# Sample rows at fixed places, routing in three parts, logits from the transposed residual

### What is the reference?

```python
def rmsnorm(x, g):
    return x * lax.rsqrt(jnp.mean(x * x, axis=-1, keepdims=True) + EPS) * g

def hier_moe(xt, r_g, r_gb, r_e, r_eb, w_gate, w_up, w_down):   # xt: 1032 rows
    g_logits = xt @ r_g + r_gb                                  # 4 groups
    g_idx = argmax(g_logits); g_w = softmax(g_logits)[g_idx]
    e_sel = (einsum('nd,gde->nge', xt, r_e) + r_eb)[g_idx]      # 4 experts of that group
    top_v, top_i = lax.top_k(e_sel, 2)
    top_w = softmax(top_v) * g_w
    combine = sum(one_hot(g_idx * 4 + top_i, 16) * top_w)
    hid = silu(xt @ w_gate[e]) * (xt @ w_up[e])                 # 256 wide, 16 experts
    return sum_e(combine[e] * (hid @ w_down[e]))

x = x + mem_attend(rmsnorm(x, nmem), ...)
x = x + hier_moe(rmsnorm(x, nf), ...)
y = rmsnorm(x, norm_final)
```

### What was edited?

- Each shared step keeps 24 rows per expert for prompt rows and 8 fixed places for the sample rows; the capacity of an expert before overflow goes from 160 to 152 prompt rows. The lists of all other steps don't wait for the sample tile, and the row numbers of the sample rows are added to the shared lists later.
- Choice, ranks and lists are made in three parts: tiles 0 to 4, tiles 5 to 7, the sample tile.
- The residual is transposed instead of the normed row. The gain is multiplied into the logit weights beforehand, the factor of the norm is applied to the logits. The logit weights (32 columns, 20 used) are stationary, in four column groups; ScalarE copies the four partial sums and one further matmul adds them.
- Rank, list and field matmuls use fp32r operands; the routing weight is split into a high and a low part.
- The transfers of experts 0 and 1 are issued after the matmuls of tile 7, ahead of the write-out of tile 7, where they were issued after the matmuls of the sample tile.

```diff
-    CAP = P + EXTRA
+    CAP = P + EXTRA - DB
-    SPLIT_T = 6
+    SPLIT_T = 5
...
-        for t in range(1, TILES):
+        for t in range(1, TILES if stage == 1 else 2):
             if t >= 2:
                 seq.append(("tok", (stage, t, 0, KB)))
             seq += [("norm", stage * TILES + t), ("fwd", (stage, t - 1))]
-            if stage == 2 and t >= 2:
-                seq.append(("route", t - 2))
+        for t in range(2, NT if stage == 2 else 0):
+            seq.append(("tok", (stage, t, 0, HALF)))
+            if t == 2:
+                seq.append(("route", 0))
+            seq.append(("fwd", (stage, t - 1)))
+            if t == 2:
+                seq.append(("rsum", 0))
+            if t == NT - 1:
+                seq.append(("rank", 0))
+            seq += [("tok", (stage, t, HALF, KB - 2)), ("route", t - 1)]
+            if t == NT - 1:
+                seq.append(("places", 0))
+            seq += [("tok", (stage, t, KB - 2, KB)), ("rsum", t - 1), ("norm", stage * TILES + t)]
+            if t == SPLIT_T:
+                seq.append(("choose", 0))
+        if stage == 2:
+            t = NT
+            seq += [("tok", (stage, t, 0, 3)), ("fwd", (stage, t - 1)), ("tok", (stage, t, 3, 4)), ("route", t - 1),
+                    ("tok", (stage, t, 4, 5)), ("rsum", t - 1), ("choose", 1), ("ids", 0), ("tok", (stage, t, 5, KB)),
+                    ("rank", 1), ("places", 1), ("ids", 1), ("norm", stage * TILES + t), ("fwd", (stage, t)), ("route", t), ("rsum", t)]
...
-        HALVES = ((0, SPLIT_T), (SPLIT_T, TILES))
+        PARTS = ((0, SPLIT_T), (SPLIT_T, NT), (NT, TILES))
-        FW = OVER + 2 * COLUMNS
+        FW = OVER + 3 * COLUMNS
...
             sp.wait_ge(s["tok_done"], 2 * TILES)
-            load_expert(0)
-            load_expert(1)
             sp.dma_start(fgain, norm_final.partition_broadcast(P)).then_inc(s["gain_in"], 16)
...
             pool.wait_ge(s["l_ids"], 1)
-            for t in (3 * TILES - 1, 3 * TILES - 2):
-                wait_h_out(pool, t)
-                wait_x_out(pool, t)
+            for j in (3 * TILES - 2, 3 * TILES - 3):
+                wait_h_out(pool, j)
+                wait_x_out(pool, j)
...
             gather_x(0)
             gather_x(1)
+            pool.wait_ge(s["l_ids"], 2)
+            wait_h_out(pool, 3 * TILES - 1)
+            wait_x_out(pool, 3 * TILES - 1)
             gather_h(2)
             gather_h(3)
...
             gate_up(0, experts_of(0))
             transpose_rows(1)
-            fields()
-            hid_transpose(0)
+            pe_ids(pe, 2)
             for st in range(1, MAIN):
                 weights_here(st)
                 gate_up(st, experts_of(st))
+                if st == 1:
+                    fields()
+                    hid_transpose(0)
...
                     if stage == 2:
+                        if t == NT - 1:
+                            sp.wait_ge(s["tok_done"], TILES + NT)
+                            load_expert(sp, 0)
+                            load_expert(sp, 1)
                         sp.wait_ge(s["res_done"], TILES + t + 1)
                         sp.dma_start(drows(d_x2, t), xb[j % 2][0:rows[t], :]).then_inc(x_out[j % 2], 16)
...
                 for k in range(KB):
-                    ins = pe.matmul(G[t % 2][0:rows[t], 0, 0:20], h3T[j % 2][:, k, 0:rows[t]], rw[:, k, :],
-                                    start=(k == 0), stop=(k == KB - 1))
+                    g = k % (P // RG)
+                    ins = pe.matmul(G[0][g * RG:(g + 1) * RG, 0, 0:rows[t]], rw[:, k, :], h3T[j % 2][:, k, 0:rows[t]],
+                                    start=(k < P // RG), stop=(k + P // RG >= KB))
                 ins.then_inc(s["r_mm"], 1)
+            def router_sum(t):
+                pe.wait_ge(s["r_ev"], t + 1)
+                if t >= 1:
+                    pe.wait_ge(s["r_L"], t)
+                pe.matmul(G[1][0:rows[t], 0, 0:20], rT[:, t % 2, 0:rows[t]], rsel[:, :], start=True, stop=True).then_inc(s["r_sum"], 1)
...
-                    pe.wait_ge(s["h_done"], j + 1)
-                    forward(MB + j, hb[j % 2], rows[t])
+                    if stage == 2:
+                        pe.wait_ge(s["res_done"], TILES + t + 1)
+                        forward(MB + j, x_at(j), rows[t])
...
-                    v.tensor_tensor(L[0:rows[i], i, :], G[i % 2][0:rows[i], 0, 0:20], rb[0:rows[i], :], ALU.add).then_inc(s["r_L"], 1)
+                    v.scalar_tensor_tensor(L[0:rows[i], i, :], G[1][0:rows[i], 0, 0:20], ssum[0:rows[i], nseq[2 * TILES + i], 3:4],
+                                           rb[0:rows[i], :], ALU.mult, ALU.add).then_inc(s["r_L"], 1)
```

More of the change, by code:

```diff
@@ L61, in build @@
     SHARED = 2
-    SPLIT_T = 6
+    SPLIT_T = 5
     PAD = 1 << 14
+    TOKB = 1 << 11
+    assert COLS < TOKB
     WR = 6
@@ L297, in build @@
         ones = sb("ones", [P, P])
-        tri = sb("tri", [P, P])
+        tri = sb("tri", [P, P], F32R)
+        ones_r = sb("ones_r", [P, P], F32R)
         cmask_at = nc.sbuf_base
@@ L306, in build @@
         gup = sb("gup", [STACK, QB * P])
-        rw = sb("rw", [P, KB, 20])
+        RG = 32
+        rw = sb("rw", [P, KB, RG])
+        rsel = sb("rsel", [P, 20])
         rb = sb("rb", [P, 20])
+        gff = sb("gff", [P, KB])
         stT = sb("stT", [P, CB, 2 * DB])
@@ L372, in build @@
         so = region("S", 0, DH)
+        sps = region("S", DH, MEM, DB * MH)
         PT = 2 * P
@@ L553, in values_in, with take @@
             return vc_in[V_IN[b]], 16 * V_IN[0:b + 1].count(V_IN[b]) + (16 * MH if V_IN[b] < 2 else 0)
+        tabr = nc.alloc_sbuf_tensor_at("tabr", [P, 4 * KB * P], F32R, offset=act_at + 4 * 2 * KB * COLS)
         taken = [0]
-        def take(n):
+        def take(n, of=tabs):
             taken[0] += n
             assert taken[0] <= 4 * KB * P
-            return tabs[:, taken[0] - n:taken[0]]
+            return of[:, taken[0] - n:taken[0]]
         def t3(ap, a):
             return ap.rearrange("p (a b) -> p a b", a=a)
-        HALVES = ((0, SPLIT_T), (SPLIT_T, TILES))
@@ L563, in build @@
-        OH = [take(2 * (b - a) * NE).rearrange("p (c t e) -> p c t e", c=2, e=NE) for a, b in HALVES]
-        M = t3(take(TILES * NE), TILES)
-        Mp = t3(take(TILES * NE), TILES)
+        PARTS = ((0, SPLIT_T), (SPLIT_T, NT), (NT, TILES))
+        OH = [take(2 * (b - a) * NE).rearrange("p (c t e) -> p c t e", c=2, e=NE) for a, b in PARTS]
+        M = t3(take(TILES * NE, tabr), TILES)
+        Mp = t3(take(TILES * NE, tabr), TILES)
         sel = t3(take(TILES * NE), TILES)
         eq = t3(take(TILES * NE), TILES)
-        run = t3(take(TILES * NE), TILES)
@@ L569, in build @@
-        NA, NB = 2 * SPLIT_T, 2 * (TILES - SPLIT_T)
+        NA, NB, NC = 2 * SPLIT_T, 2 * (NT - SPLIT_T), 2 * (TILES - NT)
         pr_ = take(3 * NA * NE)
-        prodK = [t3(pr_, 3).rearrange("p f (i e) -> p f i e", e=NE), t3(pr_[:, 0:3 * NB * NE], 3).rearrange("p f (i e) -> p f i e", e=NE)]
+        run = t3(pr_[:, 0:TILES * NE], TILES)
+        prodK = [t3(pr_, 3).rearrange("p f (i e) -> p f i e", e=NE), t3(pr_[:, 0:3 * NB * NE], 3).rearrange("p f (i e) -> p f i e", e=NE),
+                 t3(pr_[:, 0:3 * NC * NE], 3).rearrange("p f (i e) -> p f i e", e=NE)]
@@ L572, in build @@
         prodR = [pr_[:, 0:NA * NE], pr_[:, 0:NB * NE]]
[L573 to L576, removed]
-        FW = OVER + 2 * COLUMNS
+        st1 = [take(NA * MAIN, tabr).rearrange("p (c t n) -> p c t n", c=2, n=MAIN),
+               take(NB * MAIN, tabr).rearrange("p (c t n) -> p c t n", c=2, n=MAIN),
+               take(NC * MAIN, tabr).rearrange("p (c t n) -> p c t n", c=2, n=MAIN)]
@@ L578, in build @@
+        at_pos = take(2 * TILES * P, tabr).rearrange("p (c t n) -> p c t n", c=2, n=P)
+        whigh = take(2 * TILES, tabr).rearrange("p (c t) -> p c t", c=2)
+        FW = OVER + 3 * COLUMNS
         st2 = place(base["tmp"], 2 * TILES * COLUMNS).rearrange("p (i n) -> p i n", n=COLUMNS)
-        stF = place(base["tmp"] + D, 2 * TILES * FW).rearrange("p (i n) -> p i n", n=FW)
+        stF = nc.alloc_sbuf_tensor_at("stF", [P, 2 * TILES, FW], F32R, offset=arena_at + 4 * (base["tmp"] + D))
         assert 2 * TILES * COLUMNS <= D and 2 * TILES * FW <= 3 * D
@@ L621, in build @@
         cmp_ = st2[:, 0:OVER, 0:NE]
-        RANK = [G[1][:, 1, 0:(NA // 2) * NE], G[0][:, 1, 0:(NB // 2) * NE]]
-        TOTAL = G[0][:, 1, 256:256 + NE]
-        IDS = [G[1][:, 2, 0:MAIN], G[0][:, 2, 0:MAIN]]
+        RANK = [G[0][:, 1, 0:(NA // 2) * NE], G[1][:, 1, 0:(NB // 2) * NE]]
+        TOTAL = G[1][:, 1, 256:256 + NE]
+        IDS = [G[1][:, 2, h * MAIN:(h + 1) * MAIN] for h in range(3)]
+        shared_cols = tidx[:, 0:MAIN].rearrange("p (i j) -> p i j", j=NG + 1)[:, :, SHARED]
+        shared_ids = IDS[2].rearrange("p (i j) -> p i j", j=NG + 1)[:, :, SHARED]
         FLD = G[0][:, 2, 128:128 + FW]
@@ L662, in all_out, with load_expert @@
```

(170 more changed lines are left out.)

102 lines of the change are left out of this document (45 added, 57 removed).

### Where does the old version spend its time?

The page is one execution under the profiler, slowest core; times in us unless marked ns, Lnnn a source line. Parts: engine busy times, 40 slices in busy tenths (PEclk is TensorE's granted clock), DMA queues, the critical chain, the costliest instruction groups (busy, mean ns, idle before and its releaser), DMA issues.

```text
span 1095.3 us, 13905 instructions
## 1 busy us (share of the span) xinstructions
PE 1043.3 (95%) x5748; PEld 816.5 (75%) x5748; DVE 412.8 (38%) x743; ACT 361.7 (33%) x639; POOL 95.8 (9%) x108
## 2 busy tenths in 40 slices
PE   7998999999999999999999898999986999999995
PEld 6787987999999797887999786688865544454442
DVE  6834331424434546323233544232266111222223
ACT  6735421222222154211211566221120111544543
POOL 1000000000000000000000000000001122444433
PEclk9999999999999989999999999999995999999998
DMA  9670300111113225321644631543218979596821
GB/s 365 197 178 24 111 1 20 39 40 40 39 40 83 59 76 178 112 96 40 212 155 155 250 116 64 206 173 111 103 64 313 396 295 420 210 414 236 338 93 56
DMA packets 88408, 167.48 MB, mean 153 GB/s; under 512 B 19026, under 2 KB 60306, under 8 KB 81428
## 3 DMA queue, kind: packets, MB, share of 16 engines
q1 hardware_dynamic: 75380, 141.15, 36.4%
q0 software_dynamic: 12960, 25.39, 6.6%
HBM read 145.05 MB, written 43.29 MB: 172 GB/s over the span
## 4 chain that ended last, share of the span: by engine, by line
PE 85%; DVE 7%; ACT 5%; issue 2%; DMA 1%; POOL 0%; POOLq 0%; SPq 0%; ACTq 0%; DVEq 0%
PE G L1437 15%; PE G L1344 12%; PE G L1346 11%; PE G L1345 11%; PE G L820 10%; PE G L842 5%; PE G L824 3%; PE T L812 2%; PE T L1454 2%; PE G L847 1%; PE G L1485 1%; PE T L1675 1%; PE G L1697 1%; ACT arena L2014 1%; DVE arena L2159 1%
## 5 line engine op out<-in xcount | busy, mean ns | idle before, releaser
L1344 PE MATMUL G<-act_hi,w_hi 128*128 128x344 f32 x672 | 220.3, 328 | 4.6 <-DVE w_lo L2073 4.0
L1345 PE MATMUL G<-act_lo,w_hi 128*128 128x344 f32 x672 | 216.3, 322 | 0.0
L1346 PE MATMUL G<-act_hi,w_lo 128*128 128x344 f32 x672 | 216.2, 322 | 0.0
L1437 PE MATMUL G<-wt,act_hi 128*128 128x512 f32 x512 | 141.4, 398 | 1.0 <-ACT arena L1817 0.6
L1344 PEld LDWEIGHTS G<-act_hi,w_hi 128*128 128x128 f32 x672 | 128.0, 190 | 8.9 <-DVE w_lo L2073 4.3
L1345 PEld LDWEIGHTS G<-act_lo,w_hi 128*128 128x128 f32 x672 | 127.9, 190 | 0.0
L1346 PEld LDWEIGHTS G<-act_hi,w_lo 128*128 128x128 f32 x672 | 127.8, 190 | 0.0
L820 PE MATMUL G<-wring,misc 128*128 128x512 f32 x256 | 114.8, 602 | 1.2 <-ACT misc L889 1.2
L1437 PEld LDWEIGHTS G<-wt,act_hi 128*128 128x128 f32 x512 | 95.0, 188 | 23.5 <-ACT arena L1817 0.9
L712 POOL DMA_INDIRECT misc<-d_h,tidx x20 | 20.5, 1026 | 891.5 <-DVE tidx L1033 833.2
L820 PEld LDWEIGHTS G<-wring,misc 128*128 128x128 f32 x256 | 48.4, 194 | 56.5 <-issue 56.5
(11 more groups left out here) (362 smaller groups left out, 1472.0 us busy)
## 6 DMA issues: line engine op xcount, KB each, us to landing
wring<-in_w_gate_dram SPq DMA_DIRECT2D x16, 1024.0 KB, 10.9
wring<-in_w_up_dram SPq DMA_DIRECT2D x16, 1024.0 KB, 13.9
wring<-in_w_down_dram SPq DMA_DIRECT2D x16, 1024.0 KB, 16.5
arena<-in_w_in_dram SPq DMA_DIRECT2D x24, 512.0 KB, 3.9
arena<-in_x_prompt_dram SPq DMA_DIRECT2D x16, 512.0 KB, 7.1
d_x<-arena SPq DMA_DIRECT2D x16, 512.0 KB
arena<-in_cache_mem_k_dram SPq DMA_DIRECT2D x8, 1024.0 KB, 5.7
arena<-in_w_k_dram SPq DMA_DIRECT2D x8, 512.0 KB, 6.3
```

Source lines behind the costliest of these rows:

```text
L1344: pe.matmul(out, a_hi, b_hi, start=first, stop=False)
L1345: pe.matmul(out, a_hi, b_lo, start=False, stop=False)
L1346: return pe.matmul(out, a_lo, b_hi, start=False, stop=last)
L1437: ins = pe.matmul(OUT[t % 2][0:r, c, :], a[:, k, c0:c0 + r], wt[:, j + half, c * 512:(c + 1) * 512], start=(k == 0 and half == 0 and a is ...
```

### How fast was the old version?

| what | before |
|---|---|
| time, median of 3 (lowest to highest) | 1095.32 us (1095.24 to 1096.33) |
| the profiled execution: its own time, its span | 1097.2 us, 1095.3 us |
| TensorE matmul busy | 1043.3 us (95%) |
| TensorE weight load busy | 816.5 us (75%) |
| VectorE busy | 412.8 us (38%) |
| ScalarE busy | 361.7 us (33%) |
| GpSimd busy | 95.8 us (9%) |
| chain that ended last: PE, DVE, ACT, DMA | 85%, 7%, 5%, 1% |
| mean granted TensorE clock, of full speed | 0.972 |
| matmuls of the expert steps with one expert (L820 up, L842 down) | x256, x128 |

### What was predicted before the run?

TensorE bounds the dense stage and experts; between them 45.5 us are nearly all a chain of small VectorE steps and matmuls. Terms -5, -17.5, -2.5 and +2 sum to -23 us: 1072 us, range 1064 to 1084.

### What happened to the run time?

Change in run time: -1.5%.

| what | before | after |
|---|---|---|
| time, median of 4 (lowest to highest) | 1095.82 us (1095.24 to 1097.67) | 1079.99 us (1078.44 to 1081.13) |
| ratio, 95% interval | | 0.985 (0.9838 to 0.9861) |
| the profiled execution: its own time, its span | 1097.2 us, 1095.3 us | 1078.44 us, 1076.6 us |
| TensorE matmul busy | 1043.3 us (95%) | 1026.8 us (95%) |
| VectorE busy | 412.8 us (38%) | 420.8 us (39%) |

A forecast was written before the change was run, and what follows sets the result against it.

The forecast's parts named there:

- First term: Dense stage before tile 7 ends: stationary logit weights cut routing TensorE time from 10.2 us to about 5, so -5 us.
- Second term: From tile 7's end to the first expert matmul: shorter chain, gather held by expert loads until about 20 us; -17.5 us.
- Third term: Field matmuls in one pass instead of two, about -2.5 us; third step's row list and experts later relative to use, +2.
- The overflow step: Expert steps: an expert between 152 and 160 rows adds about 30 us, giving 1102 us; chance of slower 0.12.

### Why was the prediction right in its range and wrong in its terms?

The forecast was 1072 us in 1064 to 1084; 1079.99 us was measured, 15.8 us less than before where 23 had been reckoned. The main cause of the outcome is the seam between the last dense tile and the first expert matmul, which fell from 45.5 to 30.2 us, because the choice and lists of the first five tiles and the whole chain of the eight sample rows left it. With both put back and everything else of the change kept, the kernel took 1096.54 us, the time of before (ratio 1.0003, 0.9993 to 1.0012).

- **That the experts and the dense tiles are bound by TensorE and the seam by a chain of VectorE steps: right.** TensorE was busy for the whole of the stretch from tile 2 to the end of tile 7, 80.4 us before and 79.1 now. In the seam VectorE was busy 34.0 of 45.5 us, and is 22.3 of 30.1 now. Making the first gather wait for the sample rows' lists again cost 8.4 us (ratio 0.9927), and making the first five tiles' lists after tile 7 cost 6.4 us (0.9908).
- **First term, the routings in the dense stage, -5 us: mis-sized.** The size of a routing was right (about 0.7 forecast, 0.57 and 0.13 measured, against 1.70), though the row it was scaled from is a piece cut off at the end of a view (21 matmuls in 2.69 us, 0.128 each; the whole piece is 64 in 7.00, 0.109 each, which would have given 0.44 for the 0.57). The count was not: five routings stood in the stretch from tile 2 to the end of tile 7, not six, so 8.5 us and not 10.2 became 4.9, with two more routings than before. One more transposition (1.0 us) moved into the stretch too, and breaking the matmuls of a tile into three costs about 0.2 us a tile, both left out of the forecast. The stretch fell by 1.2 us. That is where the work went, not what the stationary weights are worth: with the logit weights moving again and the order kept, the kernel was 6.9 us slower (0.9913).
- **Second term, the seam, -17.5 us: right in kind, 2 us too large.** The lists stood 18 us after tile 7, one more than the 17 forecast. That the writes queued behind the two experts would hold the gather was right: the write of the normed tile 7 took 17.2 us to land where it had taken 2.6. It was sized too small. The 6 MB of weights were put at 15.4 us and the gather at 20 us after tile 7; the last weights landed 19.3 us after tile 7 (at 817.8), the normed tile behind them at 21.8, and the gather began at 22.7. What this hold costs in the end is not shown: with the two writes of tile 7 issued ahead of the weights the gather began 3.9 us sooner, and the time stayed within the noise (ratio 0.9827, 0.9808 to 0.9846, against 0.985).
- **Third term, fields -2.5 and later lists +2: the first right, the second not seen.** The field matmuls fell from 4.44 to 2.37 us. No wait for a list or for weights stands before the third step in the chain; 0.9 us went instead to a wait for ScalarE's copy before the second step, which the field matmuls had filled before. The experts' part of the span fell by 1.5 us, where 0.5 had been forecast.
- **The overflow step as the way to a slower kernel: did not happen.** The page after shows 256 and 128 matmuls in the steps of one expert, as before.

What the prediction did not see is that the loads had to move. It counted the two experts' early load as a cost alone. Before, the weights were no limit: the third transfer of expert 0, issued at 819.27 us, took 9.6 us, so that it landed 17 us ahead of the first expert matmul. With the loads back at their old place in the changed kernel, the first expert matmul waited for weights until 835.43 us instead of 828.69, and the kernel was 8.3 us slower (0.9926). Undoing any one of four parts cost 6 to 8 us, some 30 us in sum, twice the gain. Two things make the sum too large. Lists and weights are paths side by side, so the early load is worth its 8.3 us only once the lists come early. And most of what the stationary weights are worth (6.9 us) was spent again on the work that moved into the dense stage, which became only 1.2 us shorter. A price found by undoing one part is not its share. The transposed residual and the fp32r operands were not set back by themselves, so their shares stay open.

The 2.9 us between the difference of the medians (15.8) and of the spans (18.7) is the spread of the executions: the profiled one of before took 1097.2 us, 1.4 above its median, and that of after 1078.44, 1.6 below. Part of the spread arises ahead of the change: over the traces of the changed kernel and of its six edits, the first matmul of tile 2 started between 717.9 and 719.3 us.

### What carries over to other kernels?

Where two stages that keep the matrix engine full are joined by routing, cut the decision by when its inputs exist: settle early tiles inside the dense stage, and give a late, tiny tile fixed places, so that the large gather needn't wait for it. Price the paths that join at the seam (lists, rows written out, weights) one by one, for the gain of shortening one ends where the next is. On one queue, 0.5 MB that somebody waits for shouldn't be issued behind 6 MB that nobody needs yet, though what the freed time is worth must be measured: here it did not show in the kernel's time.

### What did the runs show of the hardware that was not expected?

- A write of 0.5 MB issued behind six loads of 1 MB of the same issuing engine took 17.2 us (18.7 in the kernel with moving logit weights), and 2.9 us when issued ahead of them. The Trainium skill, "DMA: Bandwidth & Descriptors", Queues, rings and completion order, says that on each DMA engine descriptors of a ring are consumed in order; the trace agrees, with 17.2 against 2.9 us.
- How long the first expert matmuls take after the seam differs from kernel to kernel by 1.6 us. TensorE had been mostly idle before them (4.2 of 10 us busy from 820 to 830 us in the changed kernel, at a granted clock of 0.50, which is 1.2 GHz), and the same 16 matmuls took from 8.59 us at a mean granted clock of 0.83 to 10.20 us at 0.70 over the eight traces. With the writes of tile 7 issued first, the gather began 3.9 us sooner but took 5.91 us beside the loads instead of 4.34, and the 16 matmuls took 10.08 us at 0.70 instead of 8.60 at 0.83. That the earlier start made them longer is not shown: with the loads at their old place they started 6.7 us later than in the changed kernel and took 10.20 us. Why the clock rose later in one than in another was not tested.
- Four column groups brought 16 matmuls with 128 moving columns to 0.57 us, a third of the 1.70 us that 20 moving columns on a stationary side of 128 had taken.
